# Output projection of a hybrid encoder block: seven block products of half the size in each direction instead of eight

## The diff under test

`z` and `w_out` are divided into 2 x 2 blocks (tokens by rows, rows by columns). Seven products of block sums and differences replace the eight plain ones. Each product takes two units of weights over three tiles of 128 tokens, so there are 14 units where there were 8, each with half the matmuls of an old one. Weight sums are formed in DRAM (`osums`) by a copy and an accumulating transfer; the one weight difference is formed in SBUF, by a negation on ScalarE and an accumulating transfer. Differences of z blocks, their low parts, and 36 adds or subtractions into `h` (12 before) are done on VectorE. The transposes of the MLP input move within the last unit and to other units of the first MLP product.

```diff
+OUT_STEPS = 2
+OUT_UNITS = 7 * OUT_STEPS
+U_IN = U_OUT + OUT_UNITS
...
+OUT_MIX = (
+    dict(a=((0, 0),), b=((0, 1), (1, 1)), to=((0, 1, 1), (1, 1, 1))),
+    dict(a=((1, 0), (0, 0)), b=((0, 0), (0, 1)), to=((1, 1, 1),)),
+    dict(a=((0, 0), (0, 1)), b=((1, 1),), to=((0, 0, 1), (0, 1, -1))),
+    dict(a=((1, 1),), b=((0, 0), (1, 0)), to=((0, 0, 1), (1, 0, 1))),
+    dict(a=((0, 0), (1, 1)), b=((1, 1), (0, 0)), to=((0, 0, 1), (1, 1, 1)), negate=True),
+    dict(a=((0, 1), (1, 1)), b=((1, 0), (1, 1)), to=((0, 0, 1),)),
+    dict(a=((1, 0), (1, 1)), b=((0, 0),), to=((1, 0, 1), (1, 1, -1))),
+)
+OUT_SUMS = (((0, 1), (1, 1)), ((0, 0), (0, 1)), ((0, 0), (1, 0)), ((1, 0), (1, 1)))
+OUT_NEGATED = 4
...
+        def out_block(u, which):
+            mix, jj = OUT_MIX[u // OUT_STEPS], u % OUT_STEPS
+            if mix["b"] in OUT_SUMS:
+                return osums[OUT_SUMS.index(mix["b"]), jj]
+            a, half = mix["b"][which]
+            return wo[:, a, jj, :, half * HALF:(half + 1) * HALF]
+        def out_place(u):
+            return raw[:, u % 4].rearrange("p (k n) -> p k n", k=2)
+        def out_sum_part(c, jj, which):
+            a, half = OUT_SUMS[c][which]
+            return wo[:, a, jj, :, half * HALF:(half + 1) * HALF]
+        def z_block(p, which, part):
+            half, a = OUT_MIX[p]["a"][which]
+            return zacc[:, 4 * a + 2 * part:4 * a + 2 * part + 2, half * THIRD:(half + 1) * THIRD]
+        def z_source(p, part):
+            return zsum[p % 4][:, 2 * part:2 * part + 2, :] if len(OUT_MIX[p]["a"]) > 1 else z_block(p, 0, part)
...
+            def out_load(u):
+                sp.wait_ge(lo_ready, U_OUT + u - 3)
+                if OUT_MIX[u // OUT_STEPS]["b"] in OUT_SUMS and u % OUT_STEPS == 0:
+                    sp.wait_ge(sums_landed[OUT_SUMS.index(OUT_MIX[u // OUT_STEPS]["b"])], 16 * (2 * STEPS + OUT_STEPS))
+                sp.dma_start(out_place(u), out_block(u, 0)).then_inc(raw_landed[u % 4], 16)
...
+            def z_high(p, part):
+                act.wait_ge(merged, KD + max(4 * a + 2 * part + 2 for _, a in OUT_MIX[p]["a"]))
+                if len(OUT_MIX[p]["a"]) > 1:
+                    act.wait_ge(z_sum, 2 * sum(len(x["a"]) > 1 for x in OUT_MIX[:p]) + part + 1)
+                if p > 3:
+                    act.wait_ge(unit_used, U_OUT + OUT_STEPS * (p - 3))
+                nc.scalar.activation(zhi[p % 4][:, 2 * part:2 * part + 2, :], z_source(p, part), ACT.Copy).then_inc(z_hi, 1)
             for m in range(KD):
                 if m > 0:
                     hi_unit(act, U_CO, m // 4, m % 4 + 1)
-                act.wait_ge(merged, KD + m + 1)
-                nc.scalar.activation(zhi[:, m], zacc[:, m], ACT.Copy).then_inc(z_hi, 1)
+                if m == 1:
+                    z_high(0, 0)
+                if m == 3:
+                    z_high(0, 1), z_high(1, 0)
+                if m == 5:
+                    z_high(1, 1)
+                if m == 6:
+                    z_high(2, 0)
+                if m == 7:
+                    z_high(2, 1)
             nc.scalar.activation(sumsq[:, 7:8], eps[:, 0:1], ACT.Sqrt)
...
+            def out_negate(u):
+                act.wait_ge(raw_landed[u % 4], 16 * (U_OUT // 4 + u // 4 + 1))
+                nc.scalar.activation(raw[:, u % 4], raw[:, u % 4], ACT.Copy, scale=-1.0).then_inc(wneg_ready, 1)
+            def out_hi(u):
+                if u // OUT_STEPS == OUT_NEGATED:
+                    act.wait_ge(wsum_landed[u % OUT_STEPS], 16)
+                else:
+                    act.wait_ge(raw_landed[u % 4], 16 * (U_OUT // 4 + u // 4 + 1))
+                act.wait_ge(unit_used, U_OUT + u - 1)
+                nc.scalar.activation(whi[:, u % 2], raw[:, u % 4], ACT.Copy).then_inc(hi_ready, 1)
+            z_high(3, 0), z_high(3, 1)
+            for u in range(1, OUT_UNITS):
+                out_hi(u)
+                if u in (3, 5, 7):
+                    z_high((u + 5) // 2, 0), z_high((u + 5) // 2, 1)
+                if u in (6, 7):
+                    out_negate(u + 2)
+                if u == 9:
+                    for i in range(TT):
+                        h_square(1, i)
+                if u == 11:
+                    x_hi(0)
             for i in range(TT):
-                h_square(1, i), h_rms(i)
+                h_square(0, i), h_rms(i)
             for part in range(2):
                 u2_evict(2 * part), u2_evict(2 * part + 1), u2_hi(0, part)
             x_hi(1)
+            for i in range(TT, NT):
+                h_square(0, i)
             for i in range(TT, NT):
                 h_square(1, i), h_rms(i)
...
+            def z_mix(p, part):
+                dve.wait_ge(merged, KD + max(4 * a + 2 * part + 2 for _, a in OUT_MIX[p]["a"]))
+                if p > 3:
+                    dve.wait_ge(unit_used, U_OUT + OUT_STEPS * (p - 3))
+                nc.vector.tensor_tensor(out=z_source(p, part), in0=z_block(p, 0, part), in1=z_block(p, 1, part),
+                                        op=ALU.subtract).then_inc(z_sum, 1)
+            def z_low(p, part):
+                dve.wait_ge(z_hi, 2 * p + part + 1)
+                nc.vector.tensor_tensor(out=zlo[p % 4][:, 2 * part:2 * part + 2, :], in0=z_source(p, part),
+                                        in1=zhi[p % 4][:, 2 * part:2 * part + 2, :].bitcast(F32), op=ALU.subtract).then_inc(z_lo, 1)
             for m in range(KD):
                 dve.wait_ge(unit_used, U_CO + m + 1)
                 dve.wait_ge(gin_landed[m % 2], 16 * ((KD + m) // 2 + 1))
+                if m > 0:
+                    dve.wait_ge(merged, KD + m)
                 nc.vector.tensor_tensor(out=gconv[:, :], in0=psum[:, m % 2, 0:TQ], in1=gin[:, m % 2], op=ALU.mult).then_inc(gated, 1)
                 dve.wait_ge(gated, m + 1)
                 dve.wait_ge(merged, KD + m)
                 nc.vector.tensor_tensor(out=zacc[:, m], in0=zacc[:, m], in1=gconv[:, :], op=ALU.add).then_inc(merged, 1)
...
+                if m == 2:
+                    z_low(0, 0)
+                if m == 3:
+                    z_mix(1, 0)
+                if m == 4:
+                    z_low(0, 1), z_low(1, 0)
+                if m == 5:
+                    z_mix(1, 1)
+                if m == 6:
+                    z_mix(2, 0), z_low(1, 1)
+                if m == 7:
+                    z_mix(2, 1), z_low(2, 0)
...
+            def h_add(p, n):
+                half, side, sign = OUT_MIX[p]["to"][n // TT]
+                i = half * TT + n % TT
+                hx = h1[:, i, side * HALF:(side + 1) * HALF]
+                wait(dve, h_ready, h_posted(p) + n)
+                nc.vector.tensor_tensor(out=hx, in0=hx, in1=bank[:, OUT_BANKS[p % 2][n % TT]],
+                                        op=ALU.add if sign > 0 else ALU.subtract).then_inc(h_ready, 1)
...
+            z_low(2, 1), z_low(3, 0), z_low(3, 1)
+            for e in range(2):
+                dve.wait_ge(h_landed[e], 16)
+            for p in range(MIXES - 1):
+                dve.wait_ge(unit_used, U_OUT + OUT_STEPS * (p + 1))
+                for n in range(TT * len(OUT_MIX[p]["to"])):
+                    h_add(p, n)
+                if p < 3:
+                    z_mix(p + 4, 0), z_mix(p + 4, 1), z_low(p + 4, 0), z_low(p + 4, 1)
+                if p == 4:
+                    h_mean(0)
+            dve.wait_ge(z_lo, 2 * MIXES)
+            dve.wait_ge(z_hi, 2 * MIXES)
+            for i in range(TT):
+                h_scale(i)
+            u2_lo(0, 0)
+            for n in range(TT * 2):
+                if n < TT - 1:
+                    dve.wait_ge(out_tile, n + 1)
+                else:
+                    dve.wait_ge(unit_used, U_IN)
+                h_add(MIXES - 1, n)
+                if n == 1:
+                    u2_lo(0, 1)
+            h_mean(TT)
...
+                if n - U_OUT in (6, 7):
+                    u = n - U_OUT + 2
+                    gp.wait_ge(wneg_ready, u % OUT_STEPS + 1)
+                    gp.dma_start(out_place(u), out_block(u, 1), accum_op=ALU.add).then_inc(wsum_landed[u % OUT_STEPS], 16)
...
+            for u in range(OUT_UNITS):
+                p, jj = u // OUT_STEPS, u % OUT_STEPS
+                pe.wait_ge(lo_ready, U_OUT + u + 1)
+                pe.wait_ge(z_lo, u + 1)
+                if p == 1 and jj == 0:
                     pe.wait_ge(merged, 2 * KD)
...
+                if p > 1 and jj == 0:
+                    pe.wait_ge(h_ready, h_posted(p - 1))
+                wh, wl = weights(u % 2, 2, HALF)
+                end = u == OUT_UNITS - 1
+                for kk in range(2):
+                    if end and kk == 1:
+                        pe.wait_ge(h_ready, h_posted(MIXES - 1))
+                        for n in range(4):
+                            h_transposes(n)
+                    for tt in range(TT):
+                        lh, ll = (x[p % 4][:, 2 * jj + kk, tt * P:(tt + 1) * P] for x in (zhi, zlo))
```

(129 more changed lines are left out.)

46 lines of the change are left out of this document (19 added, 27 removed).

## What the kernel has to compute

```python
g_a, g_c = jnp.split(jax.nn.sigmoid(gate_logits + b_gate[l]), 2, axis=-1)
h = h + (g_a * attn + g_c * conv) @ w_out[l]

u = _rms(h, norm_mlp[l])
h = h + jnp.square(jax.nn.relu(u @ w_mlp_in[l])) @ w_mlp_out[l]
```

## Baseline

| | before |
|---|---|
| median of 3 runs | 1259.75 us |
| lowest, highest | 1259.43, 1260.34 us |
| the profiled execution | 1260.22 us |
| its span in the profile | 1258.6 us |
| PE (TensorE matmul) busy | 1217.3 us, 97% |
| DVE (VectorE) busy | 860.9 us, 68% |
| ACT (ScalarE) busy | 528.9 us, 42% |
| POOL (GpSimd) busy | 512.6 us, 41% |
| share of the chain that ended last | PE 78%, issue 7%, DMA 4% |
| mean granted TensorE clock | 0.996 |

### One profiled run, no edit

How to read it: one execution, slowest core, us unless ns; L and a number is a source line. 1 busy time by engine, 2 the same in 40 slices (tenths; PEclk the granted TensorE clock), 3 DMA queues, 4 the chain that set the end, 5 groups by cost and what they waited for, 6 DMA issues and landing times.

```text
span 1258.6 us, 18355 instructions
## 1 busy us (share of the span) xinstructions
PE 1217.3 (97%) x6833; PEld 1081.8 (86%) x6833; DVE 860.9 (68%) x984; ACT 528.9 (42%) x785; POOL 512.6 (41%) x316
## 2 busy tenths in 40 slices
PE   5999999999999999999999999999989999999997
PEld 4888888888888889888888888999989998888786
DVE  4116999999987777777363215393965686676887
ACT  6234211122246765673451225544333244445555
POOL 2454433444445554463623334566666710002201
PEclk9999999999999999999999999999999999999999
DMA  6347888899899797765336222344593344438643
GB/s 191 93 134 154 202 196 181 197 239 237 177 259 233 164 215 189 166 107 145 101 105 217 80 67 81 107 131 128 141 214 121 131 139 132 134 121 214 169 133 117
DMA packets 167954, 197.04 MB, mean 157 GB/s; under 512 B 12767, under 2 KB 125469, under 8 KB 167884
## 3 DMA queue, kind: packets, MB, share of 16 engines
q1 hardware_dynamic: 133456, 147.82, 38.1%
q0 software_dynamic: 32000, 41.95, 20.8%
q10 hardware_dynamic: 2428, 6.32, 1.3%
HBM read 186.63 MB, written 76.55 MB: 209 GB/s over the span
## 4 chain that ended last, share of the span: by engine, by line
PE 78%; issue 7%; DMA 4%; POOL 3%; DVE 3%; ACT 3%; SPq 0%; ACTq 0%; POOLq 0%; DVEq 0%
PE psum L438 34%; PE psum L2116 17%; PE psum L2095 14%; PE psum L2024 3%; PE psum L2062 3%; PE psum L1900 2%; DMA raw<-in_w_mlp_in 2%; PE psum L1930 2%; POOL wlo L425 1%; PE psum L1781 1%; DMA wsums<-in_w_mlp_out 1%; POOL rawlo L1725 1%; PE psum L1912 1%; DMA raw<-in_w_mlp_out 1%; PE psum L1750 1%
## 5 line engine op out<-in xcount | busy, mean ns | idle before, releaser
L425 POOL TENSOR_TENSOR wlo<-raw,whi 128x1024 fp32r<-128x1024 f32 (+1 forms) x80 | 181.9, 2274 | 302.6 <-ACT whi L420 299.4
L1195 DVE SCALAR_TENSOR_TENSOR psum<-cs,convw,psum 128x799 f32<-128x799 f32 x196 | 189.4, 1047 | 0.0
L438 PE MATMUL psum<-uhi,whi 128*128 128x512 f32 x592 | 152.5, 338 | 0.8 <-POOL wlo L425 0.8
L438 PE MATMUL psum<-uhi,wlo 128*128 128x512 f32 x592 | 152.9, 339 | 0.0
L438 PE MATMUL psum<-ulo,whi 128*128 128x512 f32 x592 | 152.6, 339 | 0.0
L420 ACT ACTIVATE whi<-raw 128x1024 fp32r<-128x1024 f32 (+1 forms) x80 | 79.3, 991 | 117.3 <-PE psum L438 73.7
L1509 DVE TENSOR_TENSOR hid<-hid,psum 128x768 f32<-128x768 f32 x64 | 59.4, 949 | 70.8 <-PE psum L2095 38.4
L2095 PE MATMUL psum<-u2hi,whi 128*128 128x384 f32 x296 | 100.0, 338 | 4.5 <-POOL rawlo L1725 2.4
L438 PEld LDWEIGHTS psum<-uhi,whi 128*128 128x128 f32 x592 | 91.4, 188 | 14.8 <-POOL wlo L425 1.6
L438 PEld LDWEIGHTS psum<-uhi,wlo 128*128 128x128 f32 x592 | 91.7, 188 | 12.9
L438 PEld LDWEIGHTS psum<-ulo,whi 128*128 128x128 f32 x592 | 91.5, 188 | 12.5
(11 more groups left out here) (269 smaller groups left out, 3075.9 us busy)
## 6 DMA issues: line engine op xcount, KB each, us to landing
raw<-in_w_in SPq DMA_DIRECT2D x38, 512.0 KB, 4.6
isums<-in_w_mlp_in SPq DMA_DIRECT2D x32, 512.0 KB, 7.9
isums<-in_w_mlp_in POOLq DMA_DIRECT2D x32, 512.0 KB, 8.2
wsums<-in_w_mlp_out SPq DMA_DIRECT2D x32, 512.0 KB, 10.4
wsums<-in_w_mlp_out POOLq DMA_DIRECT2D x32, 512.0 KB, 9.7
raw<-wsums SPq DMA_DIRECT2D x22, 512.0 KB, 3.2
raw<-isums SPq DMA_DIRECT2D x20, 512.0 KB, 3.3
raw<-in_w_mlp_in SPq DMA_DIRECT2D x18, 512.0 KB, 3.7
```

The source lines that it names most:

```text
L425: gp.tensor_tensor(out=wlo[:, c % 2, 0:w], in0=raw[:, c % 4, 0:w], in1=whi[:, c % 2, 0:w].bitcast(F32), op=ALU.subtract).then_inc(lo_ready, 1)
L438: mm = nc.tensor.matmul(out[:, o0:o0 + n], a, b[:, k, c0:c0 + n], start=first and step == 0, stop=last and step == 2)
L1195: ins = nc.vector.scalar_tensor_tensor(out=out, in0=src, scalar=w, in1=a, op0=ALU.mult, op1=ALU.add)
```

## On the chip

The kernel now needs 1.1% more time.

| | before | after |
|---|---|---|
| median | 1259.76 us | 1274.24 us |
| lowest, highest | 1259.43, 1260.34 us | 1273.53, 1275.99 us |
| ratio after / before, 95% interval | | 1.0112 (1.0100 to 1.0124) |
| span in the profile | 1258.6 us | 1273.2 us |
| output projection in the trace, first matmul to first matmul of the MLP | 66.7 us | 79.65 us |

What follows compares the result with a forecast made beforehand. The prediction took TensorE to bound the output projection: 18.6 us of added waits against 8.2 us saved made the kernel 10.4 us slower, a forecast of 1270 us with a range of 1263 to 1276.

Steps and rivals of the forecast that it cites:

- TensorE bounds the stretch, and a wait is paid in full: Output projection: TensorE is busy throughout and nothing behind it has slack, so any wait there costs its full length.
- One product of eight is worth 8.2 us: Output projection: removing one block product of eight saves 8.2 us; a new unit of weights lasts 4.1 us on TensorE.
- Unit 1 stands behind the last difference, three roundings of z and a table load: 6.7 us: Projection start: unit 1's weights are ready near 718.4 us but wanted at 711.7, a wait of 6.7 us.
- Unit 4 stands behind z of product 4: 2.7 us: Mid-projection: unit 4's weights are ready 10.8 us after product 0 but wanted after 8.2, a wait of 2.7 us.
- Unit 8 stands behind z of product 6 and a negation: 3.8 us: Mid-projection: the same queue as for unit 4, plus a negation of 1.05 us, makes unit 8 wait 3.8 us.
- Unit 9 waits 2.9 us for its accumulating transfer: After unit 8: a transfer of 6.9 us, issued only after unit 8's queue, makes unit 9 wait 2.9 us.
- The end costs 2.5 us: Projection end: six adds and the eviction chain come behind the last unit instead of tile by tile, about 2.5 us.
- In sum 18.6 us of waits: Whole projection: added waits of 18.6 us against 8.2 saved, making the kernel 10.4 us slower.
- The way to the other side: Projection: differences and roundings run earlier, waits stay below 8 us, kernel near 1257 us; chance of over 0.2% faster 0.08.

## Looking back

### Why the prediction was right in direction, and 4 us short in size

The main cause of the slowdown is the order of ScalarE's queue. It rounds the weights of each unit and also the new blocks of z, in program order, and in three places a rounding of z that waits for VectorE stands ahead of weights that TensorE needs. With the fourteen half-size units of weights numbered from 0, TensorE waited 6.2 us before unit 1, 2.4 before unit 4 and 3.7 before unit 8, and these three units took together 6.0 us more than undisturbed units of 4.08 us, most of it at a lowered clock. At the third place a transfer that accumulates into the weights in SBUF lands at the same moment, so the order is only a part of the cause there. With these roundings put behind the weights, the negations and their transfers issued earlier, and the same work otherwise, the projection took 67.6 us instead of 79.65, and the kernel 1.0014 times the time before (1.0001 to 1.0028) instead of 1.0112.

The ledger of the projection, from the traces: 66.7 us before, less 8.2 for one block product of eight, plus 12.3 of waits for weights, plus 0.5 for the last matmuls ahead of them, plus 6.0 in the units behind them, plus 2.1 at the end (1.9 of it the wait before the transposes), is 79.4; measured 79.65. With 1.4 us by which it starts later and 0.2 us behind it, that is the 14.6 us between the two spans.

Point by point:

- *TensorE bounds the stretch, and a wait is paid in full.* Right: the time from the end of the projection to the end of the kernel is 484.3 us before and 484.5 after.
- *One product of eight is worth 8.2 us.* Right: an undisturbed new unit takes 4.08 us, half of 8.2.
- *Unit 1 stands behind the last difference, three roundings of z and a table load: 6.7 us.* Right, 6.2 (its terms add up to 6.5). The projection and the last merge both came 1.4 us later than assumed, which cancels. With unit 1's weights and the table load issued ahead of the roundings, the wait was 0.2 us.
- *Unit 4 stands behind z of product 4: 2.7 us. Unit 8 stands behind z of product 6 and a negation: 3.8 us.* Unit 4 is right: 2.4, with the low part 10.7 us after product 0 as against 10.8 (though the terms named add up to 10.4 or 11.2, with one or both roundings of z). Unit 8's 3.7 is right in size, in part by luck: its weights also needed an accumulating transfer, which the prediction did not put here. It took 8.3 us and landed at 753.7 us, just when ScalarE came to them. With z's roundings moved behind the weights, unit 8 still waited 1.5 us, for a transfer of 9.0 us.
- *Unit 9 waits 2.9 us for its accumulating transfer.* This step failed: there was no such wait. The transfer took 5.8 us, not 6.9, and the low part was ready at 763.4 us. At full clock unit 8 would have ended near 761.8 and unit 9 waited 1.6 us; slowed to 6.9 us, unit 8 ended at 764.6 and covered it. With the waits filled by other matmuls, unit 8 kept its clock, and 1.4 us of filler stood in front of unit 9.
- *The end costs 2.5 us.* Nearly right: 1.9 us before the transposes. Another 0.8 us stands in the MLP's second unit, but the MLP as a whole took only 0.2 us longer.
- *"In sum 18.6 us of waits."* The waits came to 15.0; what the sum lacked is the clock. It treated a wait as costing its own length. Behind the 6.2, 2.4 and 3.7 us waits the granted clock was 0.74, 0.72 and 0.60, matmuls started 0.43 us apart instead of 0.23, and that and the restarts cost 6.0 us in these units, and 0.5 at the ends of those ahead. Filling the waits with matmuls of no use brought the clock to 1.00 and the projection from 79.65 to 75.7 us. These 6.5 us, and the 1.4 us by which the projection starts later, outweigh the 3.6 us by which the waits were put too high, so the forecast of 1270 was 4 us low.
- *The way to the other side: the roundings run earlier, and the kernel ends near 1257.* Putting them behind the weights by hand left small waits of 5.3 us (0.2 to 1.6 each) and the kernel no faster than before. Whether the seven products can save time here stays open: a half-size unit leaves 4.1 us for a rounding of 1.06 and a low part of 2.4 to 3.1 us, but the waits left came from z's roundings, a negation and a transfer, and no run joined this order with the low parts of z moved away from GpSimd's, which by itself brought 6.0 us.

Two things the prediction did not see. VectorE operations on two SBUF operands that fell under the forming of a weights' low part on GpSimd took 2.5 and 3.1 us instead of 0.95; with the start of the order corrected, two of them, which also stood ahead of the adds of product 0, delayed these by 4.5 us and turned the wait before unit 4 into 5.7 us. Moving two such operations out of its way brought 6.0 us. And the projection starts 1.4 us later than before; with the weight sums' traffic taken away, that stayed as it was, as did the three waits and the projection (79.6 us). In the stage ahead, matmul pairs start 0.353 us apart instead of 0.347. What causes it stays open.

### What to carry to other kernels

When a step is cut into shorter units, write out the queue of every in-order engine that prepares them, at the length of the new unit: anything that waits for another engine must stand behind the next unit's preparation, not ahead of it. Price a wait of TensorE of some microseconds at more than its length: here 12.3 us of waits cost 6.5 us more around them. Look also for a second thing that ends with the wait, as the transfer did here: it stays when the first is gone. And correct all such places together before judging: the projection became 2.9 us shorter with the order mended at the start alone, 3.5 with the middle alone, and 12.0 with both.

### What the runs showed of the hardware that had not been expected

- The longer waits of TensorE were paid twice. After 2.4 us of idleness unit 4 ran at a granted clock of 0.72, after 3.7 us unit 8 at 0.60 (6.9 us for 4.1 us of work). With the roundings of z put behind the weights throughout, and waits of 0.2 to 1.6 us, the clock stayed at 1.00, and the unit behind a wait took 4.2 us instead of 4.1.
- The same wait is not followed by the same slow stretch: behind 6.2 us, unit 1 took 5.6 us in the trace of the change, 6.4 without the traffic of the weight sums and 7.0 with only the middle order changed.
- Accumulating transfers of 512 KB into SBUF took 8.3 and 5.8 us when issued 8.7 us apart (745.4 and 754.1), 9.0 and 9.6 us when issued 2.1 us apart, and 8.7 and 11.5 us when issued one right behind the other.
